# A hybrid SSD decoder layer: the decay of the chunk state moved from VectorE to ScalarE, and the own groups placed a unit sooner

**Profile.** How to read it: one execution, slowest core, us unless ns; L and a number is a source line. 1 busy time by engine, 2 the same in 40 slices (tenths; PEclk the granted TensorE clock), 3 DMA queues, 4 the chain that set the end, 5 groups by cost and what they waited for, 6 DMA issues and landing times.

```text
span 504.6 us, 6928 instructions; the slowest of 8 cores (498.4 to 504.6 us)
## 1 busy us (share of the span) xinstructions
PE 474.6 (94%) x2848; PEld 353.9 (70%) x2848; DVE 379.6 (75%) x403; ACT 289.5 (57%) x369; POOL 26.1 (5%) x45
## 2 busy tenths in 40 slices
PE   6999799999999989999968999898998999999994
PEld 6996799998989745555447985657776555555552
DVE  2989778886685865999996577876741688998884
ACT  3845654654552675656763655656641687777671
POOL 0000000000000304220020000010000000000000
PEclk9999789999999999999997999999999999999999
DMA  8943320222222374996997589987949799999950
GB/s 247 326 151 115 137 84 0 89 84 84 85 84 84 112 250 173 320 332 225 311 297 229 182 267 327 329 290 255 309 153 344 239 321 344 342 347 346 348 198 21
DMA packets 15958, 110.78 MB, mean 220 GB/s; under 512 B 1869, under 2 KB 1885, under 8 KB 3127
## 3 DMA queue, kind: packets, MB, share of 16 engines
q1 hardware_dynamic: 13901, 100.04, 58.8%
q0 software_dynamic: 1440, 8.46, 4.8%
q10 hardware_dynamic: 586, 1.84, 1.2%
HBM read 105.39 MB, written 4.95 MB: 219 GB/s over the span
## 4 chain that ended last, share of the span: by engine, by line
PE 67%; DVE 19%; DMA 6%; ACT 4%; issue 2%; DVEq 0%; ACTq 0%; SPq 0%
PE pair L757 26%; PE pair L658 19%; DVE w_lo L415 9%; DMA w_raw<-in_weights 6%; PE pair L897 5%; PE aux L685 3%; PE pair L613 2%; ACT w_hi L400 2%; DVE hbuf L1356 2%; PE aux L674 2%; PE aux L969 1%; PE pair L984 1%; PE pair L912 1%; DVE s_state L1480 1%; PE pair L881 1%
## 5 line engine op out<-in xcount | busy, mean ns | idle before, releaser
L415 DVE TENSOR_TENSOR w_lo<-w_raw,w_hi 128x2048 fp32r<-128x2048 f32 x76 | 173.2, 2289 | 45.4 <-ACT w_hi L400 44.8
L400 ACT ACTIVATE w_hi<-w_raw 128x2048 fp32r<-128x2048 f32 x76 | 145.2, 1913 | 48.8 <-DMA w_raw<-in_weights 20.5
L658 PE MATMUL pair<-u_hi,w_hi 128*128 128x258 f32 x272 | 57.6, 294 | 0.0
L658 PE MATMUL pair<-u_lo,w_hi 128*128 128x258 f32 x272 | 56.1, 289 | 0.0
L658 PE MATMUL pair<-u_hi,w_lo 128*128 128x258 f32 x272 | 56.0, 288 | 0.0
L1356 DVE SCALAR_TENSOR_TENSOR hbuf<-cbuf,opening,hbuf 128x512 f32<-128x512 f32 x60 | 45.0, 750 | 2.8 <-ACT hbuf L1055 0.6
L658 PEld LDWEIGHTS pair<-u_hi,w_hi 128*128 128x128 f32 x272 | 43.4, 196 | 1.5 <-issue 1.5
L658 PEld LDWEIGHTS pair<-u_lo,w_hi 128*128 128x128 f32 x272 | 43.6, 196 | 0.0
L658 PEld LDWEIGHTS pair<-u_hi,w_lo 128*128 128x128 f32 x272 | 43.5, 196 | 0.0
L415 DVE TENSOR_TENSOR more_lo<-more_raw,w_hi 128x2048 fp32r<-128x2048 f32 x16 | 36.4, 2290 | 5.4 <-ACT w_hi L400 5.2
L400 ACT ACTIVATE w_hi<-more_raw 128x2048 fp32r<-128x2048 f32 x16 | 30.7, 1917 | 10.6 <-PE pair L757 10.6
(11 more groups left out here) (320 smaller groups left out, 897.0 us busy)
## 6 DMA issues: line engine op xcount, KB each, us to landing
w_raw<-in_weights SPq DMA_DIRECT2D x77, 1024.0 KB, 8.2
more_raw<-in_weights SPq DMA_DIRECT2D x16, 1024.0 KB, 13.6
opening<-in_opening SPq DMA_DIRECT2D x2, 774.0 KB, 12.3
s_state<-in_state POOLq DMA_DIRECT2D x1, 1024.0 KB, 6.8
mem_raw<-in_mem_t POOLq DMA_DIRECT2D x1, 1024.0 KB, 11.3
out_state_end<-s_fin ACTq DMA_DIRECT2D x2, 512.0 KB, 10.6
out_state_new<-s_state POOLq DMA_DIRECT2D x1, 1024.0 KB, 7.3
ks_t<-in_keys_t POOLq DMA_DIRECT2D x1, 1024.0 KB, 9.2
```

The source lines that it names most:

```text
L400: nc.scalar.activation(w_hi[:, u % HRING, :], raw_slots[slot_of(u)], ACT.Copy).then_inc(hi_ready, 1)
L415: eng.tensor_tensor(lo_slots[slot_of(u)], raw_slots[slot_of(u)], w_hi[:, u % HRING, :].bitcast(F32), ALU.subtract).then_inc(lo_p if u in L ...
L658: last = nc.tensor.matmul(tile_sums(t)[:, h, 0:HALF], w, act[:, k, h * HALF:(h + 1) * HALF], start=(k == 0 and n == 0), stop=(k == KT - 1 ...
```

**Old kernel.**

| what | value |
|---|---|
| median of 3 runs | 509.92 us (508.02 to 511.01) |
| the profiled execution | 506.71 us, span of its slowest core 504.6 us |
| busy TensorE / VectorE / ScalarE / GpSimd | 474.6 / 379.6 / 289.5 / 26.1 us |
| chain that ended last | TensorE 67%, VectorE 19%, DMA 6%, ScalarE 4% |
| moved by DMA | 110.78 MB, mean 220 GB/s |

**Computes.**

```python
u = rmsnorm(x, norm_mix); proj = u @ w_in          # z | xBC | dt | pu | ga | gb
act = silu(conv(xBC)); xs, B, C = act parts         # 4 groups of 8 heads, state 128 x 64 per head
S_t = exp(dt_t * A) * S_(t-1) + dt_t * x_t B_t^T    # per head
y_t = S_t C_t + d_skip * x_t                        # then * silu(z), grouped rmsnorm, @ w_ssd_proj
yb  = (trailing mean(pu) - pu) @ pool_w * pool_scale
x   = x + (sigmoid(ga) * ya + sigmoid(gb) * yb) @ w_o
k   = mem @ w_xk; v = mem @ w_xv                    # keys and values for the cross-attention
outputs: y, the last state S of the prompt and of the sample, edges, k, v
```

**Patch.** The four own groups start one unit sooner (OWN_W), and so do three of the four steps of the sample's state and the pooled sums. ScalarE multiplies s0 by the decay in place, eight copies of 128x64 per group with the scale of each head, once the product that reads s0 is done; VectorE adds the own part to s0 one unit after the rest of the group. The tile s_fin is gone, and the end state leaves in one transfer from s0 instead of two from s_fin. On VectorE own_finish comes before state_step, and mem_lo moves one unit later. On ScalarE the weight split comes first in two of the units.

```diff
-OWN_W = (U_Z + 5, U_Z + 8, U_Z + 11, U_Z + 14)
-STATE_AT = (U_Z + 7, U_Z + 10, U_Z + 13, U_Z + 16)
+OWN_W = (U_Z + 4, U_Z + 7, U_Z + 10, U_Z + 13)
+STATE_AT = (U_Z + 7, U_Z + 9, U_Z + 12, U_Z + 15)
 MEM_AT = U_Z + 17
-U_POOLED, U_YS = U_GB + 2, U_PW
+U_POOLED, U_YS = U_GB + 1, U_PW
...
             pool.wait_ge(m_mm, 2)
-            pool.wait_ge(fin_out, 32)
...
+            def fade_start(g):
+
+                act.wait_ge(y_mm, g + 1)
+                for h in range(g * HPG, (g + 1) * HPG):
+                    part = s0[:, g, (h - g * HPG) * HD:(h - g * HPG + 1) * HD]
+                    last = nc.scalar.activation(part, part, ACT.Copy, scale=own_dec[:, h:h + 1])
+                last.then_inc(faded, 1)
+
             for u in range(U_Z, U_SSD):
...
+                if n in (0, LAG + 2):
+                    split_hi(act, u + AHEAD)
                 if n <= LAG + 2:
                     lagging(TILES + n)
...
-                split_hi(act, u + AHEAD)
+                if n not in (0, LAG + 2):
+                    split_hi(act, u + AHEAD)
+                if u - 3 in OWN_W:
+                    fade_start(OWN_W.index(u - 3))
...
-                if u - 4 in OWN_W[1::2]:
-                    g = OWN_W.index(u - 4)
-                    act.wait_ge(end_ready, g + 1)
-                    act.dma_start(o["state_end"][:, (g - 1) * GW:(g + 1) * GW], s_fin[:].rearrange("p g c -> p (g c)")).then_inc(fin_out, 16)
+                if u - 4 == OWN_W[3]:
+                    act.wait_ge(end_ready, GROUPS)
+                    act.dma_start(o["state_end"], s0[:].rearrange("p g c -> p (g c)")).then_inc(fin_out, 16)
...
+            act.wait_ge(fin_out, 16)
             values_out(0)
...
                 chain(nc.vector.tensor_tensor(y, y, y_new[g % 2][:], ALU.add))
-                if g == 2:
-                    dve.wait_ge(fin_out, 16)
-                fin = s_fin[:, g % 2, :]
-                chain(nc.vector.tensor_tensor(heads(fin), heads(s0[:, g, :]), by_head(own_dec[:, hd]), ALU.mult))
+
+            def own_end_state(g):
+
+                fin = s0[:, g, :]
+                dve.wait_ge(faded, g + 1)
                 dve.wait_ge(end_mm, g + 1)
                 nc.vector.tensor_tensor(fin, fin, aux[:, 1, :], ALU.add).then_inc(end_ready, 1)
...
+                if u - 4 in OWN_W:
+                    own_end_state(OWN_W.index(u - 4))
                 if u - 1 in OWN_W:
                     g = OWN_W.index(u - 1)
                     own_weights(g)
...
+                if u - 3 in OWN_W:
+                    own_finish(OWN_W.index(u - 3))
                 if u in STATE_AT:
                     state_step(STATE_AT.index(u))
-                if u - 3 in OWN_W:
-                    own_finish(OWN_W.index(u - 3))
                 if u == U_POOLED + 1:
                     dve.wait_ge(pool_hi, 1)
                     minus(d_lo[:], turned_bank(1), d_hi[:], pool_lo)
-                if u == MEM_AT + 1:
+                if u == MEM_AT + 2:
                     dve.wait_ge(mem_hi_s, 1)
                     nc.vector.tensor_tensor(mem_lo[:], mem_raw[:], mem_hi[:].bitcast(F32), ALU.subtract).then_inc(mem_lo_s, 1)
```

More of the change, by code:

```diff
@@ L223, in build @@
         s_state = at("s_state", [P, XT, N_STATE], r_xd + 8192)
-        s_fin = at("s_fin", [P, 2, GW], r_xd + 24576)
         d_hi, d_lo = (at(n, [P, KT, R], r_xd + 28672 + 2112 * k, R32) for k, n in enumerate(("d_hi", "d_lo")))
@@ L339, in build @@
             sem(n) for n in ("turned", "b_copied", "own_copied", "xdd_ready", "s0_mm", "s0_ready"))
-        seg_in, xend_ready, seg_mm, seg_exp, mw_ready, y_mm, y_ready, end_mm, end_ready = (
-            sem(n) for n in ("seg_in", "xend_ready", "seg_mm", "seg_exp", "mw_ready", "y_mm", "y_ready", "end_mm", "end_ready"))
+        seg_in, xend_ready, seg_mm, seg_exp, mw_ready, y_mm, y_ready, end_mm, end_ready, faded = (
+            sem(n) for n in ("seg_in", "xend_ready", "seg_mm", "seg_exp", "mw_ready", "y_mm", "y_ready", "end_mm", "end_ready", "faded"))
         smp_pre, smp_tanh, smp_act, smp_mm, smp_bc = (
@@ L474, in _ @@
             sp.wait_ge(y_stored, 32)
-            sp.wait_ge(fin_out, 32)
+            sp.wait_ge(fin_out, 16)
             sp.wait_ge(pu_out, 16)
```

**Outcome.** New time over old: 1.0135, so slower.

Six executions of the changed kernel took 516.78 us (median; 515.1 to 542.88), six of the kernel before 511.25 us (508.02 to 552.01) in the same comparison. The ratio is 1.0135, 95% interval 1.0087 to 1.0183: 1.35% slower. It is not the ratio of the two medians (1.0108): an execution counts as slow and is left out where one die lags behind the other, and of the changed kernel only those at 517.11 and 516.61 us remain. In each of these two, a pair of cores on either die stood at a lowered TensorE clock, and none of the six executions was free of such cores. So this ratio, unlike those further down, compares disturbed executions with undisturbed ones.

A forecast was written before the change was run, and what follows sets the result against it. The prediction took TensorE to bound the kernel where the change acts, with VectorE trailing until the end of gb. It summed 509.9 - 4.5 + 1 to about 506.3 us and predicted 506.0 us, range 503.0 to 510.5.

The forecast's parts named there:

- two terms of its sum: In the forecast time: 4.5 us off for the earlier pooled product, about 1 us added for delayed splits and larger store.
- TensorE waits 4.6 us at the pooled product for d_lo: At the end of gb, TensorE stands 4.6 us ahead of the pooled product (L881) while VectorE catches up.
- 7.2 us of VectorE work leave the path to it: Ahead of d_lo: 4.41 us of mem_lo and one w_lo, plus 2.8 us of four s_fin products, go away.
- The gain is 4 to 5 us: From the pooled product through sample rows and keys on TensorE, the earlier start takes 4 to 5 us off.
- 32 copies on ScalarE take 6 to 12 us: Copies of 128x64, estimated 200 to 390 ns each; most fit in 28.8 us of ScalarE idle time ahead of splits.
- The rival of the prediction: ScalarE standing for own products and last end state puts 8 us on TensorE's path: 513 us, chance of slower 0.11.
- About 1 us is given back: On ScalarE's splits and the weight loads: copies delay a split and one larger store meets the loads, about 1 us.
- An earlier start of the pooled product is kept to the end: From L881 the chain stays on TensorE through sample rows and keys, so the 4 to 5 us should be kept.

**Why the prediction was wrong on the time, and where its mechanism held.**

The forecast was 506.0 us with a range of 503.0 to 510.5; measured were 516.78 us and a ratio of 1.0135. **The main cause of the slower time is TensorE's granted clock, not the work of the kernel.** In each of the six timed executions one to three of the four pairs of cores (0 and 1, 2 and 3, 4 and 5, 6 and 7) fell, that is, both cores show a mean clock under 0.95. In the profiled one a pair went from 1.00 to 0.81 at 276 us and stayed there for 160 us. In the five executions at 515 to 517 us the cores of a fallen pair took 507.7 to 515.0 us, and those that kept the clock 492 to 503 us; the slowest core is the metric. Timed twice more beside the kernel before, the changed kernel took 506.48 us (ratio 0.9904, 0.9873 to 0.9936) and 505.28 us (0.9885, 0.9845 to 0.9925), with no single pair fallen in 14 executions; in two of them (539.51 and 529.77 us) a whole die fell.

That 506.48 and 505.28 us lie so near to the forecast is in part luck, as two terms of its sum were too small and offset each other. With ScalarE's gate of gb put ahead of a weight split, so that TensorE stood nowhere in the stretch, the kernel took 500.56 us, beside 509.79 for the kernel before and 505.28 for the changed one: 9.2 us gained, 4.7 given back, where the forecast had 4 to 5 and 1. Its terms (509.9 - 4.5 + 1) also add up to 506.4 and not to 506.3.

Step by step:

- *TensorE waits 4.6 us at the pooled product for d_lo, the low part of the pooled rows, and 7.2 us of VectorE work leave the path to it.* It held. The wait is gone on all cores. In the kernel before, putting d_lo ahead of a split and mem_lo (the low part of the memory) a unit later, with nothing else changed, gave 503.6 us, ratio 0.9899 (0.9834 to 0.9964). So the moved work and not the decay made the gain; the 2.8 us that VectorE was rid of were not needed for it.
- *The gain is 4 to 5 us.* The size of the wait was right, its price was not. Behind the wait the clock was at its lower level for some 4 us, so the pooled product took 4.89 us; without the wait it takes 2.98. With all waits of the stretch gone, putting this one back, 4.5 to 6.8 us long by core, cost 7.7 us (508.3 against 500.56).
- *32 copies on ScalarE take 6 to 12 us, most of it in its idle time.* They took 8.1 us and cost nothing: without the decay on either engine the kernel took 506.80 us against 506.48. The rival of the prediction, ScalarE standing for the own products and the last end state until the time is 513 us, did not come about (on core 0 it stood 1.3 us for the end state), though the time ended on its side.
- *About 1 us is given back, for copies that delay a split and for the larger store.* TensorE's wait was 0 to 4.1 us by core and occasion, and not for the copies, as it was 1.8 to 5.4 us without them: TensorE stood ahead of the keys for a PSUM pair that ScalarE gave free only behind a split that waited for weights. With ScalarE's gate of gb ahead of that split the wait was gone and the kernel took 500.56 us, ratio 0.9813 (0.9784 to 0.9842). Whether the larger store makes the weights late was not tried.
- *An earlier start of the pooled product is kept to the end.* This is the step that failed in the time as measured. It took the durations of the trace before for granted, thus also the clock, and no term of the sum and no rival had a fallen clock in it, though that alone moves a core by some 14 us (the median 499.1 of the cores that kept it against 513.0 of core 0 in the profile).

Is the change to blame for the falls? Not shown. For it: on the first of three later occasions no pair fell in 10 executions with TensorE's wait at the pooled product put back, while on the same occasion 4 of 6 and 1 of 5 had a fallen pair in two kernels with at most 1.7 us of wait there (the change with the decay back on VectorE, and the kernel before with d_lo and mem_lo moved). Against it: on the two other occasions no single pair fell in 25 executions of three kernels without that wait. One of the three, with 6 of the 25, left TensorE no wait at all between 200 and 290 us; in the profiles of the other two it stood 0.8 to 5.4 us ahead of the keys instead. And the kernel before, with its wait of 4.6 us, had one fallen pair too (520.1 us), in 46 executions and on that first occasion; in the comparison with which the change was first timed, one of its six took 519.9 us, whose cores are not on record. What set off the falls on the occasion on which the change was first timed stays open.

**What to carry to other kernels.**

Look at the span and granted clock of every core before reading a time: here fallen pairs, two cores of eight in the profile, turned a gain of 1% into a loss of 1.35%, as timing the same kernel again on other occasions showed. Where TensorE waits for VectorE, look for work in front of the awaited instruction that nobody needs yet; two moved blocks (503.6 us) gave as much as the whole change. An engine that works its list in order and hands a buffer free should do so ahead of an instruction that waits for a load: here that took the kernel from 505.28 to 500.56 us.

**What the runs showed of the hardware that was not expected.**

- Cores fell in pairs. In the profiled execution cores 0 and 1 stood at 0.81 while 2 and 3 of the same die stayed at 1.00, and the clock came back after 160 us with no break in the products (TensorE busy for all of the 40 us around it on core 0). At 0.81, which lies between the levels of 1.2 and 2.4 GHz, even stretches of 0.5 us show the same value. The Trainium skill, "TensorE: Matmul & The Clock Gate", section "Seeing it yourself", tells of a peak-current limiter that takes a die to 13/16 of its clock. The level agrees (0.81); that it takes a whole die does not hold for the pairs. Whole dies fell as well, in executions of 528 to 553 us and once at 516.94 us; those of 528 to 553 us came with the kernel before as with the changed one.
- In the kernel before, a wait of 4.6 us of TensorE cost 6.5 us, 4.6 and then 1.9 of a slower clock. Waits of 1.6 to 3.6 us ahead of the keys were not all free of that: on core 3 of the changed kernel timed again, which waited 3.3 us, the mean clock from 260 to 280 us was 0.91; on core 1, which waited 2.6 us, it was 1.00.
